# Layer 0's first twelve modulation columns from row blocks on TensorE, attention values of two heads together, and the RWKV inverse turned instead of multiplied

## The edit

Six edits in one. (1) The first 2048 modulation columns are loaded as eight row blocks of 128 rows by 2048 columns. Four matmuls per block, one for each group of 512 columns, each into its own 32 partitions of one PSUM bank, take the condition vector (copied to 32 columns) as weights; VectorE no longer sums columns there. x times 1/rms is formed before the modulation is ready, so only one multiply-add per block is left behind it. (2) The gate projection (16 columns, now 32) goes into four groups of 32 partitions and is folded by one matmul; it comes after the query's first products. (3) The GDN opening's order is changed accordingly on all engines, and the first weights are fetched ahead of the small tables. (4) gate1's 1024 columns come from eight row blocks on TensorE in slots 3 to 10 of the last delta walk, in place of 32 VectorE steps. (5) In RWKV's levels 3 to 6 the transposed factor is made from the current one by TensorE and copied by ScalarE, where it was updated by a product and a VectorE add. (6) The attention values of two heads are issued alternately into the two halves of the partitions.

```diff
-            for b in range(8):
-                sp.dma_start(mwin[b], wm[:, :, b * 256:(b + 1) * 256]).then_inc(mw_landed[b], 16)
+                for k in ks:
+                    sp.dma_start(mwin[k], I["w_mod"][0, k * P:(k + 1) * P, 0:2 * D]).then_inc(mw_landed[k], 16)
...
+            def first_mods(ks):
+                for k in ks:
+                    pe.wait_ge(mw_landed[k], 16)
+                    for g in range(4):
+                        m = mm(PS[g * 32:(g + 1) * 32, 3, :], cond_wide[:, k], mwin[k][:, g * S:(g + 1) * S],
+                               k == 0, k == KT - 1)
+                return m
...
-            for b in START_SUMS:
-                if b in VEC_BLOCKS:
-                    ...
-                        m = mm(PS[:, 7, 2 * b + j:2 * b + j + 1], macc[:, (2 * n + j) * P:(2 * n + j + 1) * P], ones1[:])
-                else:
-                    ...
-                            mm(PS[:, 7, 2 * b + j:2 * b + j + 1], mwin[b][:, k, j * P:(j + 1) * P], cond[:, k:k + 1],
-                               k == 0, k == KT - 1)
+            first_mods(range(2, KT)).then_inc(mwsum_ready, 1)
+            pe.wait_ge(mwsum_ready, 2)
+            for j in range(4):
+                m = mm(PS[:, 7, j:16:4], rs[:, 0, j * P:(j + 1) * P], ident[:, 0:P:32])
...
-            for k in range(KT):
-                pe.wait_ge(h_ready, k + 1)
-                m = mm(PS[0:16, 0, :], gatew[:, k], hT[:, k], k == 0, k == KT - 1)
+            def gdn_opening(products):
+                for k in range(KT):
+                    pe.wait_ge(h_ready, k + 1)
+                    next(products)
+                pe.wait_ge(gw_landed, 16)
+                for k in range(KT):
+                    g = k % 4
+                    m = mm(PS[g * 32:(g + 1) * 32, 0, :], gatew[:, k], hT[:, k], k < 4, k >= 4)
+                m.then_inc(rows_out, 1)
+                ...
+                mm(PS[0:16, 0, :], cc("fold4"), rs[:, 0]).then_inc(rows_out, 1)
...
+            for k in range(KT):
+                do.tell(ts(hT[:, k], hT[:, k], modT[:, SCALE[0] + k:SCALE[0] + k + 1],
+                           modT[:, SHIFT[0] + k:SHIFT[0] + k + 1], ALU.mult, ALU.add), h_ready, k + 1)
...
+            def row_block(k):
+                c = k // 2
+                pe.wait_ge(rest_landed[c % 2], 16 * (c // 2 + 1))
+                if k == 0:
+                    pe.wait_ge(mix_ready, GDN_PAIRS - 1)
+                for g in range(4):
+                    m = mm(PS[g * 32:(g + 1) * 32, 4, 0:256], cond_wide[:, k],
+                           mwring2[c % 2].rearrange("p k f -> p (k f)")[:, k % 2 * D + g * 256:k % 2 * D + (g + 1) * 256],
+                           k == 0, k == KT - 1)
+                if k % 2:
+                    m.then_inc(rest_used, 1)
...
+                    if not rw and m == count - 1 and ROW_SLOT <= s < ROW_SLOT + KT:
+                        row_block(s - ROW_SLOT)
...
             def rotated_heads():
                 for h in range(4):
-                    yield from rest_steps(h, 1 if h == EARLY_BLOCKS - 1 else None)
                     rotated(h)
                     yield
+                dve.wait_ge(rest_used, EARLY_BLOCKS)
+                do.tell(dve.tensor_copy(macc2[:, 0:256], PS[:, 4, 0:256]), macc_ready, 1)
...
                     products(duo(1), LTs, Xs, rw, not rw).then_inc(p_out, 1)
+                    if rw and lv > 2:
+                        ...
+                        turned(duo(3), Xs, rw, not rw).then_inc(q_out, 1)
                     yield
...
-                    products(two(bank(3)), Pst, XTs, not rw, not rw).then_inc(q_out, 1)
+                    if lv == LEVELS or not rw:
+                        products(two(bank(3)), Pst, XTs, not rw, not rw).then_inc(q_out, 1)
...
+            def inverse_turns(n):
+                for lv in range(2, LEVELS):
+                    act.wait_ge(q_out, 5 * (n - 1) + lv - 1)
+                    do.tell(fn(two(XTs), duo(3), ACT.Copy), xt_ready, 6 * (n - 1) + lv)
+                    yield
...
                 for kt in range(TT):
-                    m = mm(PS[a * C:(a + 1) * C, 5 if p % 2 else 2, kt * P:S], vall[:, kt, h],
-                           probT[h % 2][:, turn_at(kt):turn_at(kt) + S - kt * P], kt == 0, kt == TT - 1)
-                m.then_inc(o_out, 1)
+                    for a in range(2):
+                        m = mm(PS[a * C:(a + 1) * C, 5 if p % 2 else 2, kt * P:S], vall[:, kt, 2 * p + a],
+                               probT[a][:, turn_at(kt):turn_at(kt) + S - kt * P], kt == 0, kt == TT - 1)
+                m.then_inc(o_out, 2)
...
             for h in range(8):
                 turn_prob(h)
-                if h:
-                    values(h - 1)
                 if h < 6:
                     scores(h + 2)
-            values(7)
+                if h % 2:
+                    values(h // 2)
```

More of the change, by code:

```diff
@@ L73 @@
 _at = 0
-for _name, _n in (("ident", P), ("ones", P), ("eps", 4), ("blk", P), ("istack", C), ("strictT", C), ("inclT", C),
-                  ("level", LEVELS * C), ("level1T", C), ("causal", P), ("reset", S), ("fold", C), ("rope", 3),
+for _name, _n in (("ident", P), ("ones", P), ("eps", 4), ("rope", 3), ("fold4", 16), ("blk", P), ("istack", C), ("strictT", C), ("inclT", C),
+                  ("level", LEVELS * C), ("level1T", C), ("causal", P), ("reset", S), ("fold", C),
                   ("headsel", GDN_PAIRS * P)):
@@ L170, in build @@
         cursor[0] = 2 * KT * S
-        mwin = [region(KT, 256) for _ in range(8)]
+        mwin = [region(2 * D) for _ in range(KT)]
         tabs = region(3, P)
@@ L438, in _ @@
             table(small8[0:8, 1:2], I["gdn_a_log"].rearrange("a h -> h a"))
[L439 to L444, removed]
+            first_weights(0, (2, 3))
+            sp.dma_start(cst[:, FIRST_CONST:], I["const"][:, FIRST_CONST:]).then_inc(lw1_landed, 16)
+            with sp.Fori(0, GDN_PAIRS - 1) as i:
+                first_weights(i + 1)
             for j in range(4):
@@ L584, in norm_sum, with rwkv_opening @@
                 mm(PS[:, 7, :], ones, rs[:, 1]).then_inc(ss_out, 1)
-            pe.wait_ge(gw_landed, 16)
-            for k in range(KT):
-                pe.wait_ge(h_ready, k + 1)
-                m = mm(PS[0:16, 0, :], gatew[:, k], hT[:, k], k == 0, k == KT - 1)
[L590 to L595, removed]
+            def gdn_opening(products):
[7 more added lines that the diff above has]
+                m.then_inc(rows_out, 1)
+                pe.wait_ge(tabs_landed, 16 * 22)
+                for j, r in ((1, T1_ROWS), (2, T2_ROWS)):
+                    pe.transpose(PS[:, j, 0:r], tabs[0:r, j, :], ident[0:r, 0:r])
+                pe.wait_ge(rows_t, 1)
+                mm(PS[:, 4, :], ones[0:1, :], pos_f[0:1, :]).then_inc(tabs_T, 1)
+                for _ in range(2):
+                    next(products)
+                pe.wait_ge(rows_t, 2)
+                mm(PS[0:16, 0, :], cc("fold4"), rs[:, 0]).then_inc(rows_out, 1)
+                for _ in range(2 * KT - 2):
+                    next(products)
+                spread_gates(range(3))
+                for _ in range(KT):
+                    next(products)
+                spread_gates((3,))
+            def rwkv_opening(products):
+                for _ in range(2 * KT):
+                    next(products)
+                loras_ready()
             def projection(pair, j, src, landed, taken, mixed=None):
@@ L669, in level_steps @@
                     products(duo(1), LTs, Xs, rw, not rw).then_inc(p_out, 1)
+                    if rw and lv > 2:
+                        if lv == 3 and n > GDN_PAIRS + 2:
+                            pe.wait_ge(post_rs, n - 2)
+                        if lv == 4 and n < GDN_PAIRS + RWKV_PAIRS:
+                            pe.wait_ge(proj_act, 20 + (n - GDN_PAIRS) * 6 + 4)
+                        turned(duo(3), Xs, rw, not rw).then_inc(q_out, 1)
                     yield
@@ L721, in first_half @@
                             pe.wait_ge(xt_ready, 6 * n + 1)
-                        post_sum(4 + 2 * (m - 1) + 2, 1, 4)
+                        if m + 1 < count:
+                            pe.wait_ge(atok_ready, n + 1)
+                        post_sum(4 + 2 * (m - 1) + 2, 1, 5)
                     if s < 10:
@@ L743, in second_half @@
                     decayed(n + 2, rw)
+                if here and not rw and not levelled:
+                    pe.wait_ge(macc_ready, 1)
                 if here:
@@ L783, in second_half @@
                         pe.wait_ge(xs_ready, 5 * (n + 1) + 1)
+                    if not rw and not levelled:
+                        pe.wait_ge(k_ln, 4)
                     post_sum(4 + 2 * m + 1 if rw else m + 1, 0, 5)
@@ L819, in early_last, with pairs @@
                     yield from last_products(range(5), (6,))
-            def pairs(count, base, rw, sums, srcs, between, afterwards, closing):
+            def pairs(count, base, rw, sums, srcs, opening, afterwards, closing):
```

(133 more changed lines are left out.)

118 lines of the change are left out of this document (63 added, 55 removed).

## The computation

```python
cond = jax.nn.silu(c)
for layer in range(DEPTH):
    mod = cond @ w_mod[layer] + b_mod[layer]
    shift1, scale1, gate1, shift2, scale2, gate2 = jnp.split(mod, 6, axis=-1)
    h = adaln(x, shift1, scale1)
    y = gdn_mla_mixer(h, ...) if layer % 2 == 0 else rwkv7_time_mix(h, ...)
    x = x + gate1[:, None, :] * y
    h = adaln(x, shift2, scale2)
    x = x + gate2[:, None, :] * squared_relu_mlp(h, w_up[layer], w_down[layer])

def gdn_mla_mixer(h, ...):
    q, k, v, z, a, b, dq, dkv, k_rope = split_columns(h @ w_in, IN_SPLITS)
    ...
    g = -jnp.exp(a_log) * jax.nn.softplus(a + dt_bias); beta = jax.nn.sigmoid(b)
    o = chunked_gated_delta_rule(q, k, v, g, beta)      # needs a triangular inverse per chunk of 64
    ...
    o_mla = causal_block_attention(qm, km, vm)          # softmax(q k^T) v, 8 heads
    return jnp.concatenate([o_gdn, o_mla], axis=-1) @ w_out
```

## The kernel as it stood

| | us |
|---|---|
| median of 3 runs (lowest, highest) | 1944.99 (1944.31, 1945.28) |
| the profiled execution's own time | 1946.36 |
| its span | 1944.6 |
| TensorE matmul busy | 1829.2 (94%) |
| TensorE weight loads busy | 1283.1 (66%) |
| VectorE busy | 1198.6 (62%) |
| ScalarE busy | 491.6 (25%) |
| a 1024 KB block of w_mod, issue to landing (median, GpSimd's queue) | 7.6 |

### One profiled run, no edit

One profiled execution on the slowest core, in us unless ns is written; L12 is line 12 of the kernel. 1 busy time (PEld: TensorE's weight loads), 2 busy tenths in 40 slices (PEclk: granted clock), 3 DMA queues, 4 the chain that ended last, 5 costly groups with the idle time before them and its releaser, 6 DMA issues.

```text
span 1944.6 us, 39458 instructions
## 1 busy us (share of the span) xinstructions
PE 1829.2 (94%) x16775; PEld 1283.1 (66%) x16775; DVE 1198.6 (62%) x2129; ACT 491.6 (25%) x890; POOL 42.1 (2%) x56
## 2 busy tenths in 40 slices
PE   6999888888989999999999999999878899999998
PEld 6355545455468888888735555555563588888887
DVE  5445664545677788788655556566645666556663
ACT  3433232455033231000123322322211333220001
POOL 0000000100100000000000000000000000000000
PEclk6899999889989999999899999999989899999999
DMA  9211001201625665443211101101201343333331
GB/s 298 76 44 45 24 15 29 87 1 44 216 87 152 173 172 151 132 130 91 58 34 50 38 25 37 38 27 59 89 3 44 108 126 92 87 87 87 87 87 65
DMA packets 219978, 160.25 MB, mean 82 GB/s; under 512 B 13081, under 2 KB 208284, under 8 KB 219805
## 3 DMA queue, kind: packets, MB, share of 16 engines
q1 hardware_dynamic: 208924, 115.80, 21.4%
q0 software_dynamic: 10880, 41.95, 6.4%
HBM read 155.62 MB, written 2.10 MB: 81 GB/s over the span
## 4 chain that ended last, share of the span: by engine, by line
PE 83%; DVE 11%; ACT 3%; issue 2%; DMA 1%; SPq 1%; DVEq 0%; ACTq 0%
PE PS L527 83%; DVE arena L1296 1%; ACT hT L1806 1%; DMA arena<-in_w_mod_dram 1%; ACT arena L2004 1%; SPq L417 1%; DVE arena L1302 1%; ACT arena L2018 0%; DVE arena L1309 0%; DVE arena L1385 0%; DVE arena L1240 0%; DVE arena L1353 0%; DVE soft L1491 0%; DVE arena L1313 0%; DVE arena L1573 0%
## 5 line engine op out<-in xcount | busy, mean ns | idle before, releaser
L527 PE MATMUL PS<-arena 64*64 64x64 f32 (+5 forms) x12440 | 1101.4, 281 | 64.6 <-DVE arena L1309 14.1
L527 PEld LDWEIGHTS PS<-arena 64*64 64x64 f32 (+2 forms) x12440 | 775.4, 150 | 416.7 <-issue 246.7
L527 PE MATMUL PS<-hT,arena 128*128 128x256 f32 (+3 forms) x1904 | 568.5, 451 | 16.1 <-ACT hT L1806 10.7
L527 PEld LDWEIGHTS PS<-hT,arena 128*128 128x128 f32 (+2 forms) x1904 | 361.3, 194 | 158.6 <-issue 102.9
L1585 DVE TENSOR_TENSOR arena<-arena,PS 128x256 f32<-128x256 f32 x280 | 117.8, 421 | 133.0 <-PE PS L527 127.7
L2051 ACT ACTIVATE arena<-arena 128x256 f32<-128x256 f32 x128 | 53.3, 416 | 256.6 <-DVE arena L1585 256.6
L2032 ACT ACTIVATE arena<-PS 128x256 f32<-128x256 f32 x40 | 15.3, 383 | 347.5 <-PE PS L527 347.4
L1176 DVE SCALAR_TENSOR_TENSOR arena<-arena,cond 128x256 f32<-128x256 f32 x192 | 93.1, 485 | 6.9
L1552 DVE TENSOR_TENSOR arena<-arena 128x512 f32<-128x512 f32 x64 | 44.3, 692 | 78.3 <-PE PS L527 70.0
L1309 DVE SCALAR_TENSOR_TENSOR arena<-arena,PS 128x64 f32<-128x64 f32 x84 | 23.6, 281 | 96.8 <-PE PS L527 95.3
L1296 DVE TENSOR_TENSOR arena<-PS,cst 128x512 f32<-128x512 f32 x60 | 41.5, 691 | 43.4 <-PE PS L527 42.6
(11 more groups left out here) (262 smaller groups left out, 1282.3 us busy)
## 6 DMA issues: line engine op xcount, KB each, us to landing
arena<-in_w_mod_dram POOLq DMA_DIRECT2D x40, 1024.0 KB, 7.6
arena<-in_w_up_dram SPq DMA_DIRECT2D x128, 256.0 KB, 4.5
arena<-in_w_down_dram SPq DMA_DIRECT2D x128, 256.0 KB, 3.9
arena<-in_w_in_dram SPq DMA_DIRECT2D x19, 512.0 KB, 3.9
arena<-in_w_mod_dram SPq DMA_DIRECT2D x8, 1024.0 KB, 12.1
arena<-in_w_out_dram SPq DMA_DIRECT2D x4, 1024.0 KB, 6.5
arena<-in_rwkv_w_r_dram SPq DMA_DIRECT2D x8, 512.0 KB, 4.0
arena<-in_rwkv_w_k_dram SPq DMA_DIRECT2D x8, 512.0 KB, 4.0
```

Of the source, the lines that this page charges most:

```text
L527: return pe.matmul(o, l, r, start=first, stop=last)
```

## Expected

The prediction took the weight chain to bound the opening, TensorE RWKV, and softmax on VectorE and ScalarE attention. Opening -10, last walk -4, RWKV -1.5 and attention 0 gave -15.5 us, 1929.5 us, stated as 1930, range 1920 to 1942.

## Timing with the edit

Run time went down by 1.4%.

The changed kernel takes 1918.0 us (median of 4 runs, 1914.1 to 1922.5) against 1944.65 us for the kernel before (4 runs, 1942.5 to 1945.3). The ratio is 0.9859, 95% interval 0.9839 to 0.9879: 26.6 us faster by the medians.

What follows compares the result with a forecast made beforehand.

Steps and rivals of the forecast that it cites:

- RWKV, forecast -1.5 us: RWKV stage: TensorE 97.7% busy, transposed factor costs the same 16 matmuls either way, removed VectorE adds were hidden; -1.5 us.
- Opening, forecast -10 us: GDN opening: first block of h some 5 us earlier, overlapped gate products 5 us more; -10 us together.
- The gate products' time: Opening: the eight gate products, in four column groups, should overlap and take about 3 of their 8.55 us.
- Last delta walk, forecast -4 us: Last delta walk: 32 VectorE steps, some 16 us, go; row blocks add about 3.5 us of TensorE work and fetch waits; -4 us.
- a wait in it that did not come: Last delta walk: TensorE waits on the third or fourth weight fetch or both, each taking 7.6 us to land.
- Attention, forecast 0: Attention: softmax on VectorE and ScalarE sets the loop's pace, so shorter values bring nothing; 0 us.
- The feared loss: RWKV: late ScalarE copies stall TensorE, 16 us, and transfers take the walk's gain: 1951 us; slower by over 0.2%: chance 0.08.

## Review

### Why the prediction had the direction and missed the size

The forecast was 1930 us, 15 us faster; measured were 1918.0 us, 26.6 us faster. The step that failed most is RWKV's: it took an equal number of matmuls for equal time. Point by point:

- **RWKV, forecast -1.5 us, in the traces -12.5 us.** The forecast said that making the transposed factor by turning the current one on TensorE "costs the same 16 matmuls either way" as the old product, and that the VectorE adds that go were hidden. The second half was right in the steady steps. With the turn confined to the same half of the partitions and the adds still gone (the values are then wrong, the numbers of matmuls and copies the same), four steady steps took 226.2 us. With the old product put back they took 225.4 us, before 225.8 us, and in the changed kernel 220.6 us. The first half was wrong. A set of the old product used two of the four quarters of the array (a quarter is one half of the input partitions with one half of the output partitions) and took 0.82 to 0.88 us from first to last start. The turn took 0.88 us over two quarters and 0.47 to 0.59 us over all four. The Trainium skill, page "TensorEngine Tiling (Array Packing)", section "Tiling Modes", says that different tiles can load weights and multiply in parallel; the traces agree, by these 0.88 and 0.47 us. The difference is some 0.3 us less for each of the four sets in a step, in a stage where TensorE is 97.7% busy, and the steady steps became 1.1 to 1.2 us shorter. Up to its fifth step RWKV took 363.3 to 364.7 us in the four traces with the turn over four quarters, and 372.1 to 373.1 us in the three without it. That is 9.4 us between the kernel before and the changed one. The other 3.1 us of the 12.5 lie in the last three steps, which took 126.5 to 132.1 us in those four traces at differing granted clocks; before they took 129.6 us. So these 3.1 us are not shown to be the turn's.
- **Opening, forecast -10 us, in the traces -15.7 us by the first GDN output.** It is the largest single part. The gate products' time was sized well: they went from 8.55 us to 1.9 us and a fold of 1.0 us. The first GDN output gained 6.0 us beyond the start's, for 5 forecast; in the other traces with this code that gain is 3.7 to 8.1 us, so the agreement is in part luck. The first block of h came 9.7 us earlier and not 5. 5.8 us of that is shorter work behind the last landed weights (11.4 us down to 5.6). The other 3.9 us is a term that the forecast left out: loading in 8 KB rows instead of 1 KB pieces moved 424 against 349 GB/s, and the last block landed at 31.2 instead of 35.1 us. With 1 KB pieces alone put back it landed at 35.0 us and the first block of h was done at 40.6 us, which shows both parts. Whether the faster loading still counts later isn't shown: in that run the first GDN output came at 218.2 us, in the five with long rows at 216.5 to 219.2 us.
- **Last delta walk, forecast -4 us, measured -3.4 us for the walk.** The size was close, though no fetch of a row block held TensorE up as forecast: the third fetch, issued at 349.6 us, landed 5.8 us later, and the fourth, issued at 355.2 us, took 5.8 us too, where 7.6 us were reckoned. So the forecast's -4 us had a wait in it that did not come, against a gain that was reckoned too large, and that the sum comes close is in part luck. What was left out is the stretch behind it, -6.5 us. In the kernel before, TensorE was 72 to 78% busy from 370 to 400 us and was granted 0.62 to 0.87 of its clock, i.e. the lower of its two levels (1.2 and 2.4 GHz) for part of the time; after, it is kept busier and has the full clock. With the sums alone moved back to VectorE both returned: the walk took 36.9 us (before 37.5, after 34.1), the stretch from the last mix to softmax 26.0 us at a granted clock of 0.80 (before the same, after 19.7 us at 1.00), and the launch 1927.45 us. So the row blocks are worth 9.1 us in these two stretches and 9.5 us by the medians, about two thirds of it behind the walk, at the higher clock.
- **Attention, forecast 0, measured +8.7 us.** The forecast had softmax on VectorE and ScalarE set the pace, so that shorter values would bring nothing. The stage indeed gained nothing, though two heads' values took the 2.37 us of one. What was missed is that where the values stand matters. One head's values filled a gap in which TensorE waits for ScalarE's copies. In pairs they left this gap empty and came to stand ahead of the transposes that softmax's loop needs; TensorE's waits for the copies grew from 5.6 to 14.2 us, and the granted clock of the stage went from 0.95 to 0.85. With the values alone put back the stage took 72.2 us instead of 80.9, at 0.95 again, and the launch 1910.0 us instead of 1918.0. Pairing and place were put back together, so that the place is to blame is read from the traces.
- **The feared loss**, TensorE waiting for ScalarE's copies of the turned factors, 16 us in all, did not come: a steady step of 55.0 us has 53.2 us of matmuls in it, so all waits together are below 2 us.

The main causes of the gain are thus, in the traces, 15.7 us in the opening, 9.4 us of TensorE time in RWKV from using all four quarters, and 9.9 us around the last walk, less 8.7 us that the values of attention in pairs take back. The quarters, the row blocks of the walk and the values were each isolated by a run, and so were the two parts of the opening up to the first block of h. The gain of the gate products is read from the traces alone.

### What to carry to other kernels

Where TensorE is the bound, count what a set of small matmuls takes from first to last start, not how many there are: here a set of 64x64 matmuls whose input and output lie in the same half of the partitions took 0.82 to 0.88 us, and one that also writes across took 0.47 to 0.59 us. Work in a gap that must be waited out is free; before it is made cheaper and moved, ask whose input it will then stand ahead of. Taking work from another engine in a stretch where TensorE waits for it can pay most in the next stretch, through TensorE's clock: here 2.8 us in the walk and 6.3 us behind it.

### What the runs showed of the hardware that was not expected

- Rows of 8 KB from HBM loaded at 424 GB/s in the opening (a block of 1024 KB every 2.50 us), pieces of 1 KB at 349 GB/s (every 3.01 us), with the 16 DMA engines full in both (1.02 and 1.09 by the profile).
- The stretch between the last GDN mix and softmax, which TensorE fills nearly alone, took 19.7 us at a granted clock of 1.00 and 26.0 us at 0.80. It was 26.0 us where VectorE's sums stood in the walk ahead of it (TensorE busy 30.7 of 38.7 us) and 19.7 us where they did not (32.4 of 35.3 us). With the row blocks in the walk and only the opening's loads changed it took 21.4 us at 0.92, so this does not decide it alone.
- RWKV's last three steps took between 122.5 and 132.1 us in the profiled runs that share the turn (over two or four quarters), with the same matmul count; in the slowest of them the first of the three had a granted clock of 0.85, in the fastest 1.00.
